# Order of the wide and narrow products within a turned gate or up unit

## The diff under test

In a turned unit the eight 512-column products are issued first and the eight 256-column ones behind them; before, they alternated. The first gate unit has the lead transposes between the two groups, where they stood between the fourth and the fifth pair. The number of products, their operands and the number of weight loads stay.

```diff
@@ turned_unit
             for k in range(KT):
-                if k == KT // 2 and n == 0 and kind == "GT":
-                    lead_transposes(pe)
-                c = slice(k * P, (k + 1) * P)
-                nc.tensor.matmul(bank[:, b, :], hi[:, c], n2[:, k, :, :].rearrange("p s n -> p (s n)"), start=k == 0, stop=False)
-                ins = nc.tensor.matmul(bank[:, b, 0:2 * P], lo[:, c], n2[:, k, 0, :], start=False, stop=k == KT - 1)
+                nc.tensor.matmul(bank[:, b, :], hi[:, k * P:(k + 1) * P], n2[:, k, :, :].rearrange("p s n -> p (s n)"),
+                                 start=k == 0, stop=False)
+            if n == 0 and kind == "GT":
+                lead_transposes(pe)
+            for k in range(KT):
+                ins = nc.tensor.matmul(bank[:, b, 0:2 * P], lo[:, k * P:(k + 1) * P], n2[:, k, 0, :], start=False,
+                                       stop=k == KT - 1)
             ins.then_inc(gate_t_done if kind == "GT" else up_t_done, 1)
```

## The program it belongs to

```python
h = h + mix
hn2 = rms_norm(h, norm2_w[l])
h = h + (jax.nn.silu(hn2 @ w_gate[l]) * (hn2 @ w_up[l])) @ w_down[l]
...
return rms_norm(h[:, META_PAD + N_META:], final_norm_w)
```

## Where the time went without the edit

| | before |
|---|---|
| time, median of 3 runs | 400.6 us (400.25 to 400.95) |
| time of the profiled execution | 401.03 us |
| its span on the slowest core | 399.2 us (cores: 397.9 to 399.2) |
| TensorE products, busy | 390.1 us (98%) |
| TensorE weight loads, busy | 332.5 us (83%) |
| VectorE busy | 280.6 us (70%) |
| ScalarE busy | 238.4 us (60%) |
| chain that ended last | TensorE 88% |
| 512-column products of turned units (L1363) | 288, 397 to 398 ns each |
| 256-column products of turned units (L1364) | 288, 280 to 281 ns each |

### Profiler output for the unedited kernel

One profiled execution on the slowest core, in us unless ns is written; L12 is line 12 of the kernel. 1 busy time (PEld: TensorE's weight loads), 2 busy tenths in 40 slices (PEclk: granted clock), 3 DMA queues, 4 the chain that ended last, 5 costly groups with the idle time before them and its releaser, 6 DMA issues.

```text
span 399.2 us, 6182 instructions; the slowest of 8 cores (397.9 to 399.2 us)
## 1 busy us (share of the span) xinstructions
PE 390.1 (98%) x2257; PEld 332.5 (83%) x2257; DVE 280.6 (70%) x449; ACT 238.4 (60%) x421; POOL 38.8 (10%) x54
## 2 busy tenths in 40 slices
PE   8989999999999999999999999999999999999994
PEld 3878988799899888898888888888888888888883
DVE  2779978878888856769867585666666566666644
ACT  4784489788877646756556555454554546455523
POOL 0055101213131200200200000000000000000001
PEclk9999999999999999999999999999999999999998
DMA  7994951494773065537634965565556565553002
GB/s 179 291 289 148 274 189 67 159 300 155 241 265 98 0 189 187 158 113 199 217 103 163 267 202 172 198 183 189 191 179 206 172 199 179 194 192 124 2 0 106
DMA packets 21501, 69.27 MB, mean 174 GB/s; under 512 B 2656, under 2 KB 3936, under 8 KB 21472
## 3 DMA queue, kind: packets, MB, share of 16 engines
q1 hardware_dynamic: 20816, 67.83, 54.4%
q10 hardware_dynamic: 656, 1.05, 0.9%
HBM read 67.83 MB, written 1.05 MB: 173 GB/s over the span
## 4 chain that ended last, share of the span: by engine, by line
PE 88%; DMA 3%; issue 2%; SPq 2%; DVE 2%; ACT 2%; POOL 0%; ACTq 0%
PE bank L368 19%; PE bank L369 18%; PE bank L370 18%; PE bank L1363 17%; PE bank L1364 9%; DMA stage<-in_w 3%; PE bank L765 1%; PE bank L773 1%; SPq L350 1%; SPq L525 1%; DVE w_lo L342 1%; ACT w_hi L333 0%; PE bank L1284 0%; PE bank L660 0%; PE bank L681 0%
## 5 line engine op out<-in xcount | busy, mean ns | idle before, releaser
L1363 PE MATMUL bank<-xo,w_hi 128*128 128x512 f32 x216 | 77.2, 398 | 0.0
L1364 PE MATMUL bank<-xo,w_lo 128*128 128x256 f32 x216 | 60.6, 281 | 0.0
L340 DVE TENSOR_TENSOR w_lo<-stage,w_hi 128x1024 fp32r<-128x1024 f32 x36 | 44.1, 1225 | 14.0 <-ACT w_hi L331 12.8
L368 PE MATMUL bank<-wkg_hi,xt_lo 128*128 128x272 f32 (+2 forms) x158 | 50.6, 320 | 0.0
L370 PE MATMUL bank<-wkg_hi,xt_hi 128*128 128x272 f32 (+2 forms) x158 | 49.9, 316 | 0.0
L369 PE MATMUL bank<-wkg_lo,xt_hi 128*128 128x272 f32 (+2 forms) x158 | 49.9, 316 | 0.0
L1363 PEld LDWEIGHTS bank<-xo,w_hi 128*128 128x128 f32 x216 | 40.6, 188 | 9.9
L331 ACT ACTIVATE w_hi<-stage 128x1024 fp32r<-128x1024 f32 x36 | 38.0, 1057 | 17.3 <-PE bank L370 17.3
L340 DVE TENSOR_TENSOR wkg_lo<-stage,wkg_hi 128x1024 fp32r<-128x1024 f32 x26 | 32.8, 1263 | 18.3 <-ACT wkg_hi L331 18.3
L1364 PEld LDWEIGHTS bank<-xo,w_lo 128*128 128x128 f32 x216 | 40.8, 189 | 0.4
L368 PE MATMUL bank<-w_hi,xo 128*128 128x512 f32 (+1 forms) x96 | 37.5, 391 | 1.7 <-DVE w_lo L342 1.3
(11 more groups left out here) (258 smaller groups left out, 877.6 us busy)
## 6 DMA issues: line engine op xcount, KB each, us to landing
stage<-in_w SPq DMA_DIRECT2D x70, 512.0 KB, 4.3
lead<-in_w SPq DMA_DIRECT2D x16, 512.0 KB, 4.2
xt_in<-in_xt SPq DMA_DIRECT2D x14, 512.0 KB, 5.4
stage<-in_x SPq DMA_DIRECT2D x9, 512.0 KB, 5.0
x_in<-in_x SPq DMA_DIRECT2D x6, 512.0 KB, 6.3
stage<-in_first_w SPq DMA_DIRECT2D x4, 256.0 KB, 8.6
x_own<-in_x SPq DMA_DIRECT2D x2, 512.0 KB, 5.4
stage<-in_w SPq DMA_DIRECT2D x2, 408.0 KB, 10.7
```

Of the source, the lines that this page charges most:

```text
L340: ins = nc.vector.tensor_tensor(lo, stage[STAGE_OF[n]][:, c], hi.bitcast(F32), ALU.subtract)
L368: nc.tensor.matmul(o, a_l, b_h, start=first, stop=False)
L1363: nc.tensor.matmul(bank[:, b, :], hi[:, c], n2[:, k, :, :].rearrange("p s n -> p (s n)"), start=k == 0, stop=False)
L1364: ins = nc.tensor.matmul(bank[:, b, 0:2 * P], lo[:, c], n2[:, k, 0, :], start=False, stop=k == KT - 1)
```

## Measured

About level: a run takes 0.27% less time than it did.

The changed kernel takes 399.83 us (median of 14 runs, 398.77 to 400.69) beside 400.72 us for the kernel before on the same chips: ratio 0.9973, 95% interval 0.9965 to 0.9982. The ratio is 0.27% or 1.1 us less, and its interval is clear of no change; the two medians lie 0.9 us apart. Some runs with a die at a lower clock are left out of the ratio.

A forecast was written before the change was run, and what follows sets the result against it. TensorE was taken to bound the stretch without gaps, so only the spacing of starts counts. A gain of 1.2 us less a wait of 0.1 us gave -1.1 us, so 399.5 us, range 398.7 to 400.8.

The forecast's parts named there:

- faster by over 0.2%: Whole kernel: the outcome case of a time more than 0.2% lower than before, chance 0.52.
- The extra belongs to the mixing: Turned units: alternating widths cost extra; grouped products keep their own-kind spacings, 0.229 us wide and 0.120 us narrow.
- 0.03 us a unit, 1.2 us over 36 units: Turned units: eight pairs fall from 2.82 to 2.79 us when grouped, summed over all units.
- The wide spacing of 0.229 us: Grouped 512-column products: expected spacing of starts, taken from eleven at 320.74 to 323.26 us.
- A wait of at most 0.1 us: First up unit: transposes 0.4 us later delay the lead block's first low half, costing at most 0.1 us, once.
- Pairs early in the stretch run at 0.347 us: Seven pairs, 234.08 to 236.51 us, already run 0.002 us from the groups' 0.349 us.
- little changes: Whole kernel: if much of the stretch already runs at the early pairs' pace, time stays within 0.2%, chance 0.34.
- The rival, weight loads that show behind narrow products: Turned units: grouped narrow products take 0.126 us each, unit 2.84 us, kernel about 401.2 us; no separate chance given.

## Looking back

### Why the prediction was right, and which terms were off

The prediction said 399.5 us, with 398.7 to 400.8 as the range and faster by over 0.2% as the likeliest case. Measured were 399.83 us against 400.72; by the ratio of the runs 1.1 us less, by the start times of the stretch 1.01 us.

**The main cause: once settled, TensorE pays for going back and forth between widths at every product.** In every cycle but the first, a 512-column product and the 256-column one behind it took 353.3 ns on average before; among their own kind they take 226.7 and 120 ns, 346.7 together. With both products 512 columns wide and everything else alternating as before, each took 226.7 ns exactly and the extra was gone in the turned units and in the down products behind them (3.627, 3.627 and 2.720 us). So the extra needs two widths; the change between high and low weights and the shared bank do not bring it by themselves. Grouping cut the cycle of gate unit, up unit and down products from 8.387 to 8.307 us, 1.4 us over the 17 cycles behind the first.

**"The extra belongs to the mixing": right.** The forecast took the spacings of wide and narrow products from places where they stood among their own kind, one of them in the tail, where the other engines have little to do. They held in the busy stretch: 226.7 ns once settled, and 120 ns for all narrow products but the first of a group, which the second followed after 113 ns.

**"0.03 us a unit, 1.2 us over 36 units": the mechanism right, the size low.** The sum is inexact too: 36 times 0.03 us is 1.1 us, and only the rounding of its terms makes it 1.2. Behind the first two units a gate unit gained 0.044 us and an up unit 0.037, 1.38 us over 34 units. The wide spacing of 0.229 us was a mean that held the slower start of the down products behind an up unit. A gate unit comes behind wide products and has none of it (2.766 us); an up unit has it once (2.793).

**"A wait of at most 0.1 us": mis-sized, and the step that failed.** The first up unit waits for the first low half of the lead block, which VectorE makes from what the transposes deliver. It waited 0.28 us and its second product followed 0.07 us later than usual, 0.35 us. The forecast took this half to be ready at about 233.7 us, moved it by 0.4 us to 234.1, and set that against the start of the unit, 234.08. In the trace before, VectorE's operation on this half ended at 233.77; moved by 0.42 us that is 234.19, already 0.11 us late. The forecast also left out that the unit starts 0.145 us behind the end of that operation, and that the grouped gate unit would itself end 0.025 us earlier (3.647 us behind its start without the wait, where it took 3.672). These three make the 0.28 us, and the slow second product adds the 0.07. Moving the transposes ahead from behind the eighth to behind the fourth wide product removed this wait but made a new one of 0.2 us ahead of the transposes, for VectorE's product; behind the fifth, with groups of four in the other units, both were gone but for 0.035 us (first gate unit 3.686 us instead of 3.927). The two errors nearly cancel: 1.38 - 0.36 = 1.02 us, where the forecast had 1.2 - 0.1. That the total came so close is in part luck.

**"Pairs early in the stretch run at 0.347 us": true of the first cycle only.** The pairs between the transposes and the first down products settled at 346.7 ns on all eight cores, which is why the first up unit (2.774 us) had nothing to gain; the other 34 units ran at about 353 ns. So the same two widths, alternating in the same way, ran there with no extra inside the unit: the change of width does not always cost, and the state in which TensorE comes to it counts. With 320 columns the same place brought no such pace, the first up unit took 3.040 us like the later ones. What sets this state was not tried. The chance given to "little changes" for this was fair, but one further cycle of the same timeline would have settled it.

**The rival, weight loads that show behind narrow products: refuted as the main cause.** The rival had alternation cost nothing and grouped narrow products take 0.126 us each; they took 0.120, and grouping gained. A second form of it would have a narrow product too short to hide the load behind it. Transposes of 128 columns, each with a load of its own, start 109 ns apart, which puts a load near the estimated 107 ns that 256 columns stream for (256 times 0.4167 ns, the rise in spacing per column from 256 to 512). The Trainium skill, "TensorE: Matmul & The Clock Gate", section "LDWEIGHTS (loading the stationary operand)", states columns / 1.2, an estimate of 107 ns for 128 columns; the spacing of the transposes agrees. But with 320 columns, which stream for 133 ns, alternation still cost 0.037 and 0.033 us a unit against grouping, beside 0.044 and 0.037 with 256. At most a tenth or two of the effect hangs on the narrow product's length.

### What to carry to other kernels

When TensorE is the bound and has no gaps, look at the distances of starts by kind of neighbour, and compare a mixed sequence with the same products among their own kind: here 353.3 against 346.7 ns a pair; another order alone gave 0.3% of the kernel. Take the distances from several cycles, as the first one ran at another pace here. Long groups are not the point: groups of two did as well as groups of eight (cycles of 8.293 and 8.307 us), and groups of four did worse than both (8.353), so measure the group length. Where a chain through other engines hangs in the middle of the reordered work, count its distance to its producer as well as to its consumer, in products of the new order, and add the restart behind a wait.

### What the runs showed of the hardware that was not expected

The extra of a cycle over the sum of undisturbed spacings (226.7 ns for 512 columns, 146.7 for 320, 120 for 256), from the start times of the cycles behind the first (extras from unrounded values):

| order in a unit | returns to wide in a cycle | cycle, us | sum of spacings | extra, ns | per return, ns |
|---|---|---|---|---|---|
| alternating, 256 | 16 | 8.387 | 8.267 | 120 | 7.5 |
| groups of two, 256 | 8 | 8.293 | 8.267 | 27 | 3 |
| groups of four, 256 | 4 | 8.353 | 8.267 | 87 | 22 |
| one group, 256 | 2 | 8.307 | 8.267 | 40 | 20 |
| alternating, 320 | 16 | 8.807 | 8.693 | 113 | 7 |
| one group, 320 | 2 | 8.733 | 8.693 | 40 | 20 |
| alternating, all 512 | none | 9.973 | 9.973 | 0 | none |

- The price of a return depends on how many narrow products stood ahead of it: 20 to 22 ns behind four or eight, 7 behind one, only 3 behind two. It is spread over the next five or so wide products: behind eight narrow ones they started 233, 236, 228, 233, 231 ns apart, then 227. The first narrow product of a group gives 7 ns back (113 instead of 120). Part of an up unit's change is thus paid in the down products behind it (2.730 to 2.766 us for the same twelve products).
- Undisturbed spacings rise by 0.4167 ns a column, which is one column a cycle at 2.4 GHz (the granted clock is 1.00 in this stretch). On top of that stand 13.3 ns, at 256, 320 and 512 columns alike. The Trainium skill, "TensorE: Matmul & The Clock Gate", section "Back-to-back issue gap", gives columns / 2.4 + 2.5 ns for an isolated gap, an estimate of 215.8 ns at 512; the products here, float32r with a weight load each, are 11 ns above it, and the measurement decides.
- The spacings within one pattern repeat to the nanosecond: alternating ones come in turns of three pairs, 1,060 ns in all.
- What inside TensorE makes a return cost this, and why two is the best length of four tried, stays open. That two widths are a condition is shown by the run with one width. That they are not enough is shown by the first cycle of the kernel before, where eight alternating pairs of 512 and 256 columns took 2.774 us, the sum of the undisturbed spacings, before the later units settled at 2.810 and 2.830. Part of the extra came later: the down products behind these pairs took 2.762 us, beside 2.747 in later cycles.
